# Where a two-block kernel puts its spare matmuls: other filler counts, another order of projection units and of row loads

## The chip, the cores and the metric

The kernel runs on one core of a Trainium2 chip. The metric is the device time of one execution in microseconds (us), lower is better. Three timed runs of the kernel before gave 3281.16, 3286.91 and 3299.04 us, so the median is 3286.91 us. Inputs are float32. Large products are computed from a high and a low part of each operand (three matmuls instead of one), which is why the same tile names occur with H and L.

## The reference

Two transformer blocks run one after the other on a sequence of 1024 tokens of width 1024. The first block has stick-breaking attention (8 heads of 64) beside an RWKV-7 time mix (8 heads of 64), gates, an output projection and a gated feed-forward net. The second has forgetting attention (8 heads), a spatial gate over chunks of 128 tokens, an output projection and a feed-forward net with a short convolution. Cut to what the change touches:

```
# block 1
proj = rms_norm(x) @ w_in                     # q, k, v | r, k, v, lora | gates : 42 units of 128 columns
o_sb = stick_breaking_attention(q, k, v)      # per pair of heads: 8 blocks of 128 queries
o_rw = rwkv7_time_mix(...)                    # per pair of heads: 16 chunks of 64 steps, state carried
# block 2
proj = rmsnorm(h) @ w_in2                     # forget column | q, k, v per pair | u, vg per pair : 21 units
att  = forgetting_attention(q, k, v, log_f)   # softmax(q k^T + c_i - c_j), 8 heads, 8 blocks of queries
sg   = u * (w_spatial @ rmsnorm(vg) + b)      # per pair of groups
```

## The kernel before, in words

Every engine has its own instruction stream, written out in stages A to H, and engines meet only at semaphores. TensorE (PE) is the engine that is busy most. Two stages matter here: B (block 1's projections, attention and time mix) and F (the same for block 2).

In both, the input projection is not done first. It is cut into *pieces*, each of three 128x512 matmuls (line 606), and pieces are put between the small dependent steps of attention and time mix, so that PE has something to do while it would wait. A *unit* is 16 pieces and gives 128 projection columns: a first half (8 pieces) and a second half. `fill(n)` issues the next n pieces on PE. The streams of ScalarE (ACT) and VectorE (DVE) call `fill` with the same counts at their own places: ACT copies the half that was finished **by the previous call** out of PSUM (line 620) and, at a unit's end, makes the high part of the weights two units on (line 301); DVE makes the low part (line 306). SyncE (SP) stores the finished unit to the DRAM tensor u_scratch and loads the weights four units on. The attention later loads its rows back from there. So a call moved on one engine is moved on three, and the total number of pieces is the same wherever they stand.

Stage B runs over four pairs of heads, p = 0 to 3. For each: `start_fill`; turn v (line 1248); 16 attention steps with `att_pieces` each (5 for p = 0, else 4); `lora_fill`; seven `prep_fill` counts between the preparations of the time mix (lines 1238 to 1320); 8 steps of `n_fill`; `inv_fill` (8, 8, 8) beside a triangular inverse that DVE computes; seven single pieces between the quad products; the *chain*, 14 state steps in which PE's product (line 1447) and DVE's update (line 1180) alternate, with `chain_fill` pieces behind each product; then `tail_fill`, in front of and behind the transposes of line 1467 that need DVE's group norm (line 1209). After the last DVE operation of a pair (line 1217) GpSimd (POOL) stores the result, and ACT of the next pair waits for that store before it copies q (line 795), k (line 798) and v (line 800); DVE then splits them (lines 984, 988, 993). All of this must be done before the first product of the attention (line 1262).

Stage F has one forget unit and then `F_UNITS`: for each pair of heads q, k and v (parts 0, 1, 2) and the gate's u and vg (parts 3, 4). 80 pieces stand ahead of its loop. The loop has 64 steps G, 8 for each head; eight steps are a *phase* ph, l is the step in the phase, and `pieces_F` gives the pieces of a step by phase. Phases 1, 3 and 5 are those in which the rows of the next pair are taken up: ACT and DVE at `queries_keys(ph + 1)` and `values(ph + 1)`, PE at `turn_values(ph + 1)` (line 2488), always at l = 2 on PE, right behind the product of G + 3 and ahead of its fill. SP issues the loads of those rows in its loop over units, each behind a wait that the unit's store has landed:

```
e.wait_ge(s_evac, 2 * (NO + u) + (3 if u == 0 else 2))
e.dma_start(u_scr[u, :, 1:S + 1], staged_F[u % 2][:, 1:S + 1])...
if u + 4 < NF: load(u + 4)
...
unit_ready_F(e, u)                      # the store of unit u has landed
(queries_rows, keys_rows, values_rows, gate_rows)[part](p)
```

## Time and profile before

The profiled execution took 3286.91 us, 1.7 us more than its span of 3285.2 us.

| | us or share |
|---|---|
| span | 3285.2 |
| profiled execution | 3286.91 |
| PE busy | 3034.4 (92%) |
| DVE busy | 1635.2 (50%) |
| ACT busy | 1071.7 (33%) |
| POOL busy | 365.2 (11%) |
| mean granted PE clock | 0.96 of full speed |
| stage B, from the first filler to the end of the last pair | about 27 to 1050 |
| stage F, its loop of 64 steps | about 2059 to 2406 |

The chain that ended last gives 81% of the span to PE. PE's matmuls are pipelined and their ends are modelled, so two matmuls that follow each other at 0.23 us are each shown with some 0.39 us; the distance of the starts is what counts. A timeline row reads: start, duration, engine, line, operation, tiles out<-in, count, and in brackets how long the engine had been idle before it and what released it. A PE row without brackets had no idle time ahead of it.

### The profile page before, as it was taken

How to read it: one execution, taken by the hardware profiler on the slowest of the kernel's cores; microseconds unless marked ns; L12 is line 12 of the kernel's file. 1: busy time of each engine (PE TensorE's matmuls, PEld its weight loads, DVE VectorE, ACT ScalarE, POOL GpSimd, SP SyncE). 2: the span in 40 equal slices, each digit the busy share in tenths (PEclk: the TensorE clock that was granted, in tenths of full speed). 3: DMA queues.
4: the chain of work that ended last, by engine and by line, in shares of the span. 5: the costliest groups of instructions: out<-in, count | busy, mean ns of one | idle time of the engine just before them, and what ended most of it. 6: DMA issues, size and time to landing. Idle time of an engine off the chain costs nothing.

```text
span 3285.2 us, 38177 instructions
## 1 busy us (share of the span) xinstructions
PE 3034.4 (92%) x15147; PEld 2486.3 (76%) x15147; DVE 1635.2 (50%) x2124; ACT 1071.7 (33%) x1553; POOL 365.2 (11%) x365
## 2 busy tenths in 40 slices
PE   6889999999979879999999998999987999999996
PEld 5767777777757657888888876788766788888885
DVE  3555575674674453333333345555645455444545
ACT  3531542532532352111111124555743222112212
POOL 2210210200221200000000001333411000000000
PEclk8999999999989889999999999999988999999998
DMA  3222212212222542111111113333234211111112
GB/s 124 77 92 62 82 59 66 90 52 78 86 86 95 185 147 90 45 57 51 38 45 61 48 58 132 102 123 119 101 115 147 71 55 53 38 45 60 48 38 96
DMA packets 218919, 264.31 MB, mean 80 GB/s; under 512 B 11154, under 2 KB 175264, under 8 KB 218800
## 3 DMA queue, kind: packets, MB, share of 16 engines
q1 hardware_dynamic: 199472, 201.41, 19.2%
q0 software_dynamic: 13520, 44.48, 4.0%
q10 hardware_dynamic: 5808, 16.79, 1.8%
q8 instruction: 80, 1.31, 0.2%
q14 instruction: 39, 0.32, 0.0%
HBM read 201.77 MB, written 60.88 MB: 80 GB/s over the span
## 4 chain that ended last, share of the span: by engine, by line
PE 81%; DVE 9%; DMA 3%; ACT 3%; issue 2%; POOL 1%; SPq 0%; ACTq 0%; DVEq 0%
PE PS L321 28%; PE PS L606 19%; PE PS L344 19%; PE PS L1382 2%; PE PS L1348 1%; PE PS L1285 1%; PE PS L1274 1%; PE PS L2556 1%; DMA sb_branch<-u_scratch 1%; PE PS L1764 1%; PE PS L2543 1%; PE PS L1262 1%; PE PS L1441 1%; PE PS L1263 1%; DVE hL L404 1%
## 5 line engine op out<-in xcount | busy, mean ns | idle before, releaser
L606 PE MATMUL PS<-hH,w_H 128*128 128x512 f32 x1072 | 457.1, 426 | 40.0 <-DVE w_L L306 21.6
L606 PE MATMUL PS<-hH,w_L 128*128 128x512 f32 x1072 | 428.8, 400 | 0.0
L606 PE MATMUL PS<-hL,w_H 128*128 128x512 f32 x1072 | 427.5, 399 | 0.0
L321 PE MATMUL PS<-hH,w_H 128*128 128x512 f32 x1344 | 416.1, 391 | 8.9 <-DVE w_L L306 8.9
L321 PE MATMUL PS<-hL,w_H 128*128 128x512 f32 x1344 | 415.3, 390 | 0.0
L321 PE MATMUL PS<-hH,w_L 128*128 128x512 f32 x1344 | 414.8, 390 | 0.0
L306 DVE TENSOR_TENSOR w_L<-w_raw,w_H 128x1024 fp32r<-128x1024 f32 x192 | 239.5, 1249 | 315.5 <-ACT w_H L301 314.1
L1888 DVE TENSOR_TENSOR ffn_sum<-ffn_sum,PS 128x1024 f32<-128x1024 f32 x176 | 214.7, 1220 | 300.7 <-PE PS L344 300.7
L321 PEld LDWEIGHTS PS<-hH,w_H 128*128 128x128 f32 x1344 | 252.1, 188 | 63.6 <-issue 9.7
L321 PEld LDWEIGHTS PS<-hH,w_L 128*128 128x128 f32 x1344 | 253.1, 188 | 53.0
L321 PEld LDWEIGHTS PS<-hL,w_H 128*128 128x128 f32 x1344 | 253.1, 188 | 53.0
L606 PEld LDWEIGHTS PS<-hH,w_H 128*128 128x128 f32 x1072 | 208.9, 195 | 88.2 <-DVE w_L L306 24.0
L606 PEld LDWEIGHTS PS<-hH,w_L 128*128 128x128 f32 x1072 | 206.8, 193 | 47.2
L301 ACT ACTIVATE w_H<-w_raw 128x1024 fp32r<-128x1024 f32 x192 | 201.8, 1052 | 114.8 <-PE PS L344 95.9
L606 PEld LDWEIGHTS PS<-hL,w_H 128*128 128x128 f32 x1072 | 208.3, 194 | 36.3 <-issue 1.7
L344 PE MATMUL PS<-down_H,hidden_H 128*128 128x512 f32 x704 | 221.8, 397 | 13.0 <-issue 11.7
L344 PE MATMUL PS<-down_H,hidden_L 128*128 128x512 f32 x704 | 219.8, 394 | 0.0
L344 PE MATMUL PS<-down_L,hidden_H 128*128 128x512 f32 x704 | 219.1, 393 | 0.0
L1872 ACT ACTIVATE hidden_H<-hidden 128x1024 fp32r<-128x1024 f32 x44 | 46.7, 1060 | 527.7 <-DVE hidden L1933 527.7
L1851 ACT ACTIVATE conv_out<-PS,conv_columns 128x1024 f32<-128x1024 f32 x44 | 53.1, 1207 | 393.0 <-PE PS L321 382.9
L344 PEld LDWEIGHTS PS<-down_H,hidden_H 128*128 128x128 f32 x704 | 132.9, 191 | 43.1 <-issue 12.5
L1896 DVE SCALAR_TENSOR_TENSOR conv_out<-PS,conv_columns,conv_out 128x1023 f32<-128x1023 f32 x44 | 56.4, 1282 | 208.5 <-ACT conv_out L1851 208.5
(395 smaller groups left out, 4548.8 us busy)
## 6 DMA issues: line engine op xcount, KB each, us to landing
w_raw<-in_w_in SPq DMA_DIRECT2D x63, 512.0 KB, 4.2
u_scratch<-unit_staged SPq DMA_DIRECT2D x50, 512.5 KB, 4.6
w_raw<-in_w_up SPq DMA_DIRECT2D x44, 512.0 KB, 3.7
w_raw<-in_w_ffn_gate SPq DMA_DIRECT2D x22, 512.0 KB, 3.7
w_raw<-in_w_ffn_up SPq DMA_DIRECT2D x22, 512.0 KB, 3.7
down_raw<-in_w_ffn_down SPq DMA_DIRECT2D x11, 1024.0 KB, 4.9
down_raw<-in_w_down SPq DMA_DIRECT2D x11, 1024.0 KB, 5.1
u_scratch<-unit_staged_f SPq DMA_DIRECT2D x21, 512.0 KB, 4.2
```

The source lines that it names most:

```text
L301: e.activation(wH[c % 2][:, :, :], raw[c % 2][:, :, :], ACT.Copy).then_inc(s_wH, 1)
L306: e.tensor_tensor(wL[c % 2][:, :, :], raw[c % 2][:, :, :], f32(wH[c % 2][:, :, :]), ALU.subtract).then_inc(s_wL, 1)
L321: mm = e.matmul(PS[:, bank + half, :], w[:, k, :], x[:, k - x0, half * HALF:(half + 1) * HALF], start=(i == 0 and j == 0), stop=(i == len( ...
L344: mm = e.matmul(PS[:, bank + half, :], x[:, k, tok * P:(tok + 1) * P], w[:, half * HALF:(half + 1) * HALF], start=(first and j == 0), stop ...
L404: e.tensor_tensor(hL[:, :, dst], turned(tag, b), f32(hH[:, :, dst]), ALU.subtract)\
L606: mm = e.matmul(PS[:, f.bank(o, half), :], w[:, k0 + k, :], x[:, k, half * HALF:(half + 1) * HALF], start=(k == 0 and j == 0), stop=(k == ...
L1262: e.matmul(z, q, kH[h][:, x0:x1], start=True, stop=False, skip_group_check=True)
L1382: mm = e.matmul(PS[:, 2 + q, blk(j)], lhsT[:, 4 * q + j, :], rhs[:, 4 * q + j, :], start=True, stop=True)
L1851: e.activation(cvo[:, :], bank2(2 * u), ACT.Identity, bias=cvt[:, o + 3:o + 4], scale=cvt[:, o + 2:o + 3]).then_inc(sem(f"{tag}_conv_start ...
L1872: e.activation(hdH[:, j, :], hf[:, :], ACT.Copy).then_inc(sem("hidden_H"), 1)
L1888: e.tensor_tensor(yacc[:, b, :], yacc[:, b, :], bank2(4 + 2 * (b % 2)), ALU.add).then_inc(added, 1)
L1896: e.scalar_tensor_tensor(out=cvo[:, 1:S], in0=x[:, 0:S - 1], scalar=cvt[:, o + 1:o + 2], in1=cvo[:, 1:S], op0=ALU.mult, op1=ALU.add)\
```

## The change

In stage B filler pieces move between places: the start of a pair has 8 instead of 14; the 8 lora pieces of pair 0 go; the first preparation count is 6 instead of 8; the chain has 2 pieces instead of 1 behind each product in pairs 0 to 2; the tail has (4, 4, 0) instead of (7, 3, 0), and (3, 0, 0) instead of (5, 0, 0) in the last pair. In stage F the units of a pair come in the order q, k, v instead of v, q, k; SP loads a pair's q, k and v rows together, once the third unit is stored, instead of each behind its own unit; ACT and DVE do `queries_keys` at l = 1 instead of 2; and the piece counts by phase are (4, 4, 6, 4, 6, 4, 4, 0) instead of (5, 3, 7, 3, 7, 3, 4, 0). The number of pieces is 336 in stage F and 736 in stage B both before and after.

```diff
-        prep_fill = lambda p: (0,) * 7 if p == LAST else (8, 5, 5, 4, 4, 4, 4)
+        prep_fill = lambda p: (0,) * 7 if p == LAST else (6, 5, 5, 4, 4, 4, 4)
...
-        chain_fill = 1
-        start_fill = (8, 6)
-        lora_fill = lambda p: 8 if p == 0 else 0
-        tail_fill = lambda p: (5, 0, 0) if p == LAST else (7, 3, 0)
+        chain_fill = lambda p: 1 if p == LAST else 2
+        tail_fill = lambda p: (3, 0, 0) if p == LAST else (4, 4, 0)
...
             for p in range(NPAIR):
-                for n in start_fill:
-                    fill(n)
+                fill(8)
...
-                fill(lora_fill(p))
                 fill(prep_fill(p)[0])
...
-                    fill(chain_fill)
+                    fill(chain_fill(p))
...
-        F_UNITS = [(part, 0) for part in (2, 0, 1)]
+        F_UNITS = [(part, 0) for part in range(3)]
         for p_ in range(NPAIR):
-            F_UNITS += [(part, p_ + 1) for part in (2, 0, 1) if p_ + 1 < NPAIR] + [(4, p_), (3, p_)]
+            F_UNITS += [(part, p_ + 1) for part in range(3) if p_ + 1 < NPAIR] + [(4, p_), (3, p_)]
...
-        pieces_F = lambda G: (5, 3, 7, 3, 7, 3, 4, 0)[G // NB]
+        pieces_F = lambda G: (4, 4, 6, 4, 6, 4, 4, 0)[G // NB]
...
-            def values_rows(p):
-                if p:
-                    e.wait_ge(sem("v_att_turned"), NPAIR + 2 * p)
-                e.dma_start(vf_F[:, :], u_scr[unit_F(2, p), :, 1:S + 1]).then_inc(sem("v_loaded"), 16)
-
-            def queries_rows(p):
-                if p:
-                    e.wait_ge(sem("qkv_split"), 5 * NPAIR + 3 * (2 * p - 1) + 1)
-                e.dma_start(qn_F[:, :], u_scr[unit_F(0, p), :, 1:S + 1]).then_inc(sem("q_loaded"), 16)
-
-            def keys_rows(p):
+            def attention_rows(p):
                 if p:
                     e.wait_ge(sem("qkv_split"), 5 * NPAIR + 3 * (2 * p - 1) + 2)
+                    e.wait_ge(sem("v_att_turned"), NPAIR + 2 * p)
+                e.dma_start(qn_F[:, :], u_scr[unit_F(0, p), :, 1:S + 1]).then_inc(sem("q_loaded"), 16)
                 for h in range(2):
                     for to in range(2):
                         e.dma_start(kd_F[h][to * HD:(to + 1) * HD, :],
                                     u_scr[unit_F(1, p), h * HD:(h + 1) * HD, 1:S + 1]).then_inc(sem("k_loaded"), 16)
+                e.dma_start(vf_F[:, :], u_scr[unit_F(2, p), :, 1:S + 1]).then_inc(sem("v_loaded"), 16)
...
                 part, p = F_UNITS[u - 1]
-                if part == 3:
+                if part in (2, 3):
                     unit_ready_F(e, u - 1)
-                if part != 4:
                     unit_ready_F(e, u)
-                    (queries_rows, keys_rows, values_rows, gate_rows)[part](p)
+                    (attention_rows if part == 2 else gate_rows)(p)
...
-                if l == 2 and ph + 1 < PH:
-                    queries_keys(ph + 1)
-                    values(ph + 1)
+                if ph + 1 < PH:
+                    if l == 1:
+                        queries_keys(ph + 1)
+                    if l == 2:
+                        values(ph + 1)
```

SP in stage F, units 4 to 6, which are the second pair's, before. A store (L2101), a weight load (L294), then a row load:

```order
L2101 DMA u_scratch<-unit_staged_f 128x1024
L294 DMA w_raw<-in_w_in 128x8x128
L2073 DMA v_rows_f<-u_scratch 128x1024
L2101 DMA u_scratch<-unit_staged_f 128x1024
L294 DMA w_raw<-in_w_in 128x8x128
L2078 DMA q_rows_f<-u_scratch 128x1024
L2101 DMA u_scratch<-unit_staged_f 128x1024
L294 DMA w_raw<-in_w_in 128x8x128
L2085 DMA k_twice_f<-u_scratch 64x1024 x4
```

The same units after the change (the store is L2086):

```order
L2086 DMA u_scratch<-unit_staged_f 128x1024
L294 DMA w_raw<-in_w_in 128x8x128
L2086 DMA u_scratch<-unit_staged_f 128x1024
L294 DMA w_raw<-in_w_in 128x8x128
L2086 DMA u_scratch<-unit_staged_f 128x1024
L294 DMA w_raw<-in_w_in 128x8x128
L2066 DMA q_rows_f<-u_scratch 128x1024
L2069 DMA k_twice_f<-u_scratch 64x1024 x4
L2071 DMA v_rows_f<-u_scratch 128x1024
```

The v and q loads have moved behind the third store, and v is now the last of them.

ACT in the first steps of phase 1, before. L2246 begins a step, L2238 and L2230 are its copies and its exponential, L620 and L301 belong to the filler:

```order
L2230 ACTIVATE prob,denominator<-prob,minus_max 128x384
L620 ACTIVATE unit_staged_f<-PS 128x512
L2246 ACTIVATE o_upper_f<-PS 64x256
L2238 ACTIVATE weights_turned_f<-PS 128x2x128
L2230 ACTIVATE prob,denominator<-prob,minus_max 128x512
L2246 ACTIVATE o_upper_f<-PS 64x256
L2238 ACTIVATE weights_turned_f<-PS 128x3x128
L2230 ACTIVATE prob,denominator<-prob,minus_max 128x640
L2201 ACTIVATE q_stacked_f<-q_rows_f 64x1024
L2203 ACTIVATE k_twice_H_f<-k_twice_f 128x1024
L2210 ACTIVATE v_tok_HL_f<-PS 128x8x64
```

After the change:

```order
L2214 ACTIVATE prob,denominator<-prob,minus_max 128x384
L620 ACTIVATE unit_staged_f<-PS 128x512
L301 ACTIVATE w_H<-w_raw 128x1024
L2230 ACTIVATE o_upper_f<-PS 64x256
L2222 ACTIVATE weights_turned_f<-PS 128x2x128
L2214 ACTIVATE prob,denominator<-prob,minus_max 128x512
L2185 ACTIVATE q_stacked_f<-q_rows_f 64x1024
L2187 ACTIVATE k_twice_H_f<-k_twice_f 128x1024
L2230 ACTIVATE o_upper_f<-PS 64x256
L2222 ACTIVATE weights_turned_f<-PS 128x3x128
L2214 ACTIVATE prob,denominator<-prob,minus_max 128x640
```

The copies of q and k have moved one step forward, ahead of the copies and the exponential of the step l = 2, and a unit now ends in front of the copy of l = 0 (L301 stands behind L620).

## Rows read from the trace of the kernel before

**Rows 1.** Page, part 1: busy time, share of the span, count.
```profile
PE 3034.4 (92%) x15147; PEld 2486.3 (76%) x15147; DVE 1635.2 (50%) x2124; ACT 1071.7 (33%) x1553; POOL 365.2 (11%) x365
```

**Rows 2.** Timeline of a late chain step of pair 0, PE and DVE.
```profile
330.55 0.33 PE L1447 MATMUL PS<-b_inc,g_turned 128*128 128x64 f32 x2
...
331.46 0.33 PE L1447 MATMUL PS<-b_inc,g_turned 128*128 128x64 f32 x2
...
330.92 0.29 DVE L1180 SCALAR_TENSOR_TENSOR b_inc<-PS,exp_l_end,k_inc 128x64 f32<-128x64 f32 x1 [0.64 <-PE PS L1447]
```

**Rows 3.** Timeline from pair 0's tail to pair 1's first attention product.
```profile
342.77 1.09 PE L1467 MATMUL PS<-ident,a_tok_nak_v 128*128 128x128 f32 x8 [0.61 <-DVE a_tok_nak_v L1209]
...
355.32 1.03 PE L1248 MATMUL PS<-ident,v_rows 128*128 128x128 f32 x8
...
358.82 0.45 PE L1262 MATMUL PS<-k_twice_H,q_stacked 128*128 128x128 f32 x1 [2.46 <-DVE v_tok_HL L993]
...
349.82 2.14 ACT L795 ACTIVATE q_stacked<-q_rows 64x1024 fp32r<-64x1024 f32 x2 [2.54 <-DMA o_scratch<-bonus_v]
351.98 2.01 ACT L798 ACTIVATE k_twice_H<-k_twice 128x1024 fp32r<-128x1024 f32 x2
...
354.49 2.36 DVE L988 TENSOR_TENSOR k_twice_L<-k_twice,k_twice_H 128x1024 fp32r<-128x1024 f32 x2
```

**Rows 4.** Timeline behind pair 0's attention, PE and ACT.
```profile
193.32 0.50 PE L606 MATMUL PS<-hH,w_H 128*128 128x512 f32 x1 [3.84 <-ACT unit_staged L620]
...
204.33 3.79 PE L1238 MATMUL PS<-tanh_xw_xa,lora 64*128 64x512 f32 x8 [5.03 <-ACT sigmoid_xg L881]
...
192.67 0.60 ACT L620 ACTIVATE unit_staged<-PS 128x512 f32<-128x512 f32 x1 [9.59 <-DMA o_scratch<-o_att]
193.16 1.05 ACT L301 ACTIVATE w_H<-w_raw 128x1024 fp32r<-128x1024 f32 x1
```

**Rows 5.** Timeline of pair 0's start, ACT's queue and PE.
```profile
80.91 0.34 ACTq L775 DMA_DIRECT2D q_rows<-u_scratch  x1
...
90.88 1.97 PE L1248 MATMUL PS<-ident,v_rows 128*128 128x128 f32 x8 [5.93 <-DMA v_rows<-u_scratch]
```

**Rows 6.** Timeline of pair 1's inverse, PE and DVE.
```profile
508.10 0.50 PE L606 MATMUL PS<-hH,w_H 128*128 128x512 f32 x1 [4.02 <-DVE w_L L306]
...
514.60 0.61 PE L1382 MATMUL PS<-inverse,n_ab_rb 128*128 128x128 f32 x4
...
505.69 1.23 DVE L1134 TENSOR_TENSOR b_tok<-PS,norm_inverse 128x1024 f32<-128x1024 f32 x1
```

**Rows 7.** Windows: us, busy times of PE to POOL, PE clock, DMA.
```profile
508.00:514.00 6.00, 5.90 (x19) 4.70 (x20) 0.05 (x1) 0.00 (x0) 0.00 (x0) 0.72 0.55 177
```

**Rows 8.** Timeline of stage F, start of phase 1: PE, ACT, SP's queue.
```profile
2112.12 0.27 PE L2543 MATMUL PS<-ident,prob 128*128 128x128 f32 x1
...
2119.50 0.71 PE L2488 MATMUL PS<-ident,v_rows_f 64*128 64x64 f32 x8
...
2113.50 0.59 ACT L620 ACTIVATE unit_staged_f<-PS 128x512 f32<-128x512 f32 x1
...
2122.39 1.06 ACT L2203 ACTIVATE k_twice_H_f<-k_twice_f 128x1024 fp32r<-128x1024 f32 x1 [1.22 <-DMA k_twice_f<-u_scratch]
...
2109.10 0.32 SPq L2101 DMA_DIRECT2D u_scratch<-unit_staged_f  x1
...
2114.09 2.37 SPq L2085 DMA_DIRECT2D k_twice_f<-u_scratch  x4
```

**Rows 9.** Timeline of phase 3's first and third step on PE.
```profile
2200.86 0.27 PE L2543 MATMUL PS<-ident,prob 128*128 128x128 f32 x1
...
2209.90 0.71 PE L2488 MATMUL PS<-ident,v_rows_f 64*128 64x64 f32 x8
```

**Rows 10.** Timeline: first product of stage F's loop, and a wait of phase 2.
```profile
2063.29 0.48 PE L2532 MATMUL PS<-k_twice_H_f,q_stacked_f 128*128 128x128 f32 x1 [3.42 <-DVE k_twice_L_f L2335]
...
2168.12 0.50 PE L606 MATMUL PS<-hH,w_H 128*128 128x512 f32 x1 [1.16 <-ACT unit_staged_f L620]
```

More of the change, by code:

```diff
@@ L978, in dve_B @@
             for p in range(NPAIR):
-                for n in start_fill:
-                    fill(n)
+                fill(8)
                 e.wait_ge(sem("qk_H_written"), at(2, p, 4))
@@ L1030, in dve_B @@
                     last_wide(f, fill)
-                fill(lora_fill(p))
                 fill(prep_fill(p)[0])
@@ L1187, in dve_B @@
                         e.tensor_tensor(rt4, b4(4 + j), rt4, ALU.add).then_inc(sem("ru_taken"), 1)
-                    fill(chain_fill)
+                    fill(chain_fill(p))
                 fill(tail_fill(p)[0])
@@ L1232, in pe_B @@
             for p in range(NPAIR):
-                for n in start_fill:
-                    fill(n)
+                fill(8)
                 def wide(bank, lhsT, rhs, rows=slice(0, P)):
@@ L1302, in pe_B @@
                     last_wide(f, fill)
-                fill(lora_fill(p))
                 fill(prep_fill(p)[0])
@@ L1451, in pe_B @@
                         rb_z(c - 1)
-                    fill(chain_fill)
+                    fill(chain_fill(p))
                 e.wait_ge(sem("state_written"), at(NCH - 2, p, NCH - 2))
@@ L2453, in dve_F @@
                     spatial_taken(gate_in[ph])
-                if l == 2 and ph + 1 < PH:
-                    queries_keys(ph + 1)
-                    values(ph + 1)
+                if ph + 1 < PH:
+                    if l == 1:
+                        queries_keys(ph + 1)
+                    if l == 2:
+                        values(ph + 1)
                 if ph in gate_in:
```

## The prediction, as it stood before the changed kernel ran

> **What bounds the kernel now.** I read the page first, then the timeline of PE with its idle times, then the other engines' timelines round each idle time. PE is busy for 92% of the span [rows 1], so the time is PE's work plus the few places where it waits. The change leaves PE's work as it is: 736 pieces in stage B and 336 in stage F, before and after. So I count elapsed time. A piece put where PE never waits costs its full length; one taken from in front of a wait gives back only what makes the end of that wait earlier. The price of a piece: from the transposes at 342.77 to those at 355.32 PE does 17 pieces and 8 transposes of 1.09 us, without a wait [rows 3]: (12.55 - 1.09) / 17 = 0.67; I take 0.68 us.
>
> Is the chain such a dense place? In its late steps PE issues the product at 330.55 and the next at 331.46, 0.91 us apart, with one piece between, and neither has an idle time; DVE waits 0.64 us for PE [rows 2]. So PE already hides DVE's update with one piece. The second finds nothing to cover.
>
> **Stage B, part by part.** I counted pieces from the start of the stage: the change takes 24 out of the three stretches tail plus start (8 each), 6 out of pair 0's start, 10 from behind pair 0's attention (8 lora, 2 preparation), 4 out of the preparations of pairs 1 and 2; it puts 42 into three chains (14 steps each) and 2 into the last attention step of pair 3, where 61 pieces were left before and 63 are now. The 44 added cost 44 x 0.68 = 29.9 us. Against that:
>
> - Tail plus start, three times. DVE's norm, not PE, sets 342.77 (0.61 us of idle): taking 3 pieces from ahead of it gives nothing. Behind it PE would reach the v transposes at 355.32 - 5 x 0.68 = 351.9. But ACT first waits for the stored result until 349.82, copies q and k until 353.99, and only then v; DVE splits k until 356.85, then v (about 1.2) [rows 3]. The product moves from 358.82 to about 358.3. Three times -0.5; longer idle times keep the clock low a little longer, +0.5 each. Sum 0, bounds -3 and +5.
> - Behind pair 0's attention. ACT is held by the store of o_att until 192.67, whatever PE does; PE waits 3.84 us for ACT's copy, then 5.03 for the tanh and sigmoid inputs [rows 4]. With 6 pieces instead of 16 PE is done earlier and waits for the same thing. ACT has one weight split (about 1 us) less ahead: -0.9, bounds -2 and 0.
> - Pair 0's start. ACT issues the q load at 80.91, after the copy that belongs to the second start call; without that call it does so about 4 us earlier. Then the store of v's unit is last. q, k and v (2 MB) took until 90.88, 9.97 us from the first issue [rows 5]. I take v 4.1 us earlier, bounds -6 and -2.5.
> - Preparations of pairs 1 and 2: PE has no idle time there and ACT's and DVE's inputs move with it. 4 x 0.68 = -2.7, bounds -2.7 and 0.
> - The inverse. PE's 24 pieces run beside it, but the low weights of the second next unit are made by DVE only behind it. Pair 1 enters with 367 pieces done, meets a unit it has no weights for after 17, waits 4.02 us, and needs 6.5 us for the last 7 (4.8 at their usual pace) [rows 6]. After the change it enters at 355: 24 pieces end at 379, before 384 where that unit starts. So the quads move from 514.60 to 508.9, and DVE's last input is ready at 506.9: -5.7. Pair 2 repeats it (542 becomes 534; unit boundary at 560): -5.2. Pair 0 moves from 192 to 176, the same place in a unit: nothing. Sum -10.9, bounds -13 and -7.
> - DVE's weight splits now fall into the chain more often, with 0.68 us more cover but over 1 us long, and into the eight n steps of pairs 1 and 2: +1.6, bounds 0 and 4. The last attention step had one piece and some wait: -0.5.
>
> Stage B: 29.9 + 0 - 0.9 - 4.1 - 2.7 - 10.9 + 1.6 - 0.5 = +12.4.
>
> **Stage F.** The fewer pieces in phase 0 (4 a step, not 5) let the third unit of the second pair end with phase 0 instead of one step before its end, and ACT copies it in the first step of phase 1. Take that step's first PE row, 2112.12, as zero. ACT's copy ends at +2.0 (2113.50 + 0.59). The store takes 5.0 us (2109.10 to 2114.09), so SP issues q, four k, v at +7.0. The k loads alone took 8.3 us (2114.09 to 2122.39) [rows 8]; all six together 9.97 [rows 5], plus 1.0 since POOL's 512 KB of c_keys start in the middle (bounds 0 and 3). v lands at +17.9. PE wants it at 2119.50 = +7.4, now with two pieces more in front, +8.75. Wait: 9.1 us; before it was none. v used to be the pair's first unit, loaded long before. Phases 3 and 5 (units 11 and 16) are alike: PE arrives at 9.04 + 1.36 = +10.4 [rows 9], the store I take at 4.4 there: 6.9 each. Sum 22.9, bounds 15 and 31. Behind PE's wait: ACT sits at the k copy, one step earlier than before, so the copies, exponential and DVE work of l = 2 start some 9 us late; PE's 4 pieces after turning v cover that.
>
> At 508 to 514, after 4 us of idle, the granted clock was 0.72 of full speed, a mixture of its levels 1.2 and 2.4 GHz [rows 7], and 7 pieces cost 1.7 us more; I add 2 for each of the three waits, +6, bounds 0 and 9. The Trainium skill, "TensorE: Matmul & The Clock Gate", HAM oscillation, says that a wait for a DMA which lets PE fall idle throttles the next burst to half rate: by that rule the three waits cost more than their length, and the trace agrees.
>
> At the loop's start v is now also last: q, k and v instead of k alone, 9.97 - 8.3 or a little more, on top of a wait of 3.42 [rows 10]: +1.9, bounds 0.5 and 4. Two waits of PE for ACT's copy in phases 2 and 4 (1.16 at 2168.12) [rows 10] go, since ACT's pile at l = 2 loses two copies and phases have 6 pieces for 7: -2.3, bounds -3 and 0.
>
> The Trainium skill, "DMA: Bandwidth & Descriptors", Measured, has 1 MB at 341 GB/s; by that figure 2 MB would be an estimated 6.1 us and the three waits some 12 us shorter in all, a time near 3316. The rows show 9.97 us for them here, so I keep that.
>
> Stage F: 22.9 + 6 + 1.9 - 2.3 = +28.5. All: +40.9 on the profiled execution's 3286.91, which is also the median: 3328.
>
> **Rivals.**
> A, the rows land in time. If store and loads together took under 8.75 - 2.0 = 6.8 us, stage F would gain 2 instead of losing 28: 3286.9 + 12.4 - 0.4 = 3299. For: single row loads of 512 KB are quick. Against: k alone landed 1.2 us late for ACT at l = 2 even when stored a step earlier [rows 8].
> B, the chain's second piece is free, because it fills a gap between product and update that modelled ends hide: -28.6, 3299. Against: the 0.91 us cadence and DVE's 0.64 us wait [rows 2].
> C, faster: PE's own count sets every stretch. Then each piece taken out of a start shortens it by 0.68 (24 + 10 + 6 of them, not 0.5 a stretch), the rows keep pace with PE, and only the inverse (-10.9) and phases 2 and 4 (-2.3) are left: 3274. It decides if the way from DVE's norm over store, ACT copies and DVE splits takes less than 12 pieces, 8.2 us. It takes 358.8 - 343.9 = 14.9 [rows 3].
> D, slower still: while ACT and DVE are held in phases 1, 3 and 5, turned weights of the next step are late too, a second wait of some 4 us each and longer at low clock: 3345. For: both stand in order behind the k copy. Against: PE does its 4 pieces first.
> That the change would not do what it says I exclude: the order of SP's loads shows it.
>
> **How the numbers follow.** Forecast 0.67, A 0.12, B 0.05, C 0.05, D 0.11. About 0.5% (16 us) is what a measurement can tell from no change here. A and B, and most of C, are within it: same 0.17; a little of C and of the forecast's tail: faster 0.03; the forecast and D: slower 0.80. The bounds of the unknown costs, added as if independent, give 3314 to 3342; leaving out A, B and C on one side and half of D on the other, the range is 3306 to 3344.
>
> **What would show it.** In the changed trace: (1) three PE waits of 6 to 10 us on v_rows_f in the third step of phases 1, 3 and 5, with a clock near 0.5 to 0.8 behind; (2) the load of q issued on SP about 5 us behind the store of the v unit; (3) chain steps of 1.6 us without idle, so three chains some 9.5 us longer each; (4) waits ahead of the first attention product (2.46 before) near 5.3, and one of about 17 us for the sigmoid behind pair 0's attention; (5) no wait for w_L behind the inverse in pairs 1 and 2, but one still in pair 0. I am wrong if (1) is missing, or if the chain steps stay below 1.3 us.

## The result

The changed kernel took 3343.19 us, median of 4 runs (3335.13 to 3343.66), against 3286.43 for the kernel before on the same chip: a ratio of 1.0162 with a 95% interval of 1.0129 to 1.0194. It is 57 us slower. The forecast was 3328 with a range of 3306 to 3344; the sign is right, the forecast is 15 us too low, and the time lies 0.8 us inside the range's upper end.

The profiled execution took 3347.95 us, 4.8 us above the median of its kernel, so its trace is some 5 us too long against 3343. Page, part 1, of the changed kernel: busy time and share of each engine, as [rows 1].

```profile
PE 3051.1 (91%) x15147; PEld 2502.2 (75%) x15147; DVE 1633.9 (49%) x2124; ACT 1073.1 (32%) x1553; POOL 360.7 (11%) x365
```

PE has the same 15147 matmuls. Its busy time is 17 us longer, though it does the same work: those are matmuls at a lower clock. The rest of the 61 us by which the span grew is waiting.

**Stage F.** PE's timeline of the changed kernel at the loop's start and in phases 1, 3 and 5, then SP's queue, POOL's load and ACT's two copies of phase 1, to be read beside [rows 8, 9, 10]:

```profile
2088.99 1.08 PE L2476 MATMUL PS<-ident,v_rows_f 64*128 64x64 f32 x8 [6.31 <-DMA v_rows_f<-u_scratch]
...
2153.82 1.09 PE L2476 MATMUL PS<-ident,v_rows_f 64*128 64x64 f32 x8 [11.49 <-DMA v_rows_f<-u_scratch]
...
2253.92 1.09 PE L2476 MATMUL PS<-ident,v_rows_f 64*128 64x64 f32 x8 [9.04 <-DMA v_rows_f<-u_scratch]
...
2354.95 1.09 PE L2476 MATMUL PS<-ident,v_rows_f 64*128 64x64 f32 x8 [10.49 <-DMA v_rows_f<-u_scratch]
...
2133.51 0.27 PE L2531 MATMUL PS<-ident,prob 128*128 128x128 f32 x1
...
2135.50 0.32 SPq L2086 DMA_DIRECT2D u_scratch<-unit_staged_f  x1
...
2139.89 0.32 SPq L2066 DMA_DIRECT2D q_rows_f<-u_scratch  x1
2140.26 3.25 SPq L2069 DMA_DIRECT2D k_twice_f<-u_scratch  x4
2143.56 0.58 SPq L2071 DMA_DIRECT2D v_rows_f<-u_scratch  x1
...
2139.04 0.59 POOL L2141 DMA_DIRECT2D c_keys<-c_scratch  x1
...
2148.21 1.06 ACT L2185 ACTIVATE q_stacked_f<-q_rows_f 64x1024 fp32r<-64x1024 f32 x1 [9.44 <-DMA q_rows_f<-u_scratch]
2152.76 1.06 ACT L2187 ACTIVATE k_twice_H_f<-k_twice_f 128x1024 fp32r<-128x1024 f32 x1 [3.49 <-DMA k_twice_f<-u_scratch]
```

The three waits are 11.49, 9.04 and 10.49 us, 31.0 together, where there was none. Take phase 1's first row, 2133.51, as zero: the store is issued at +2.0, lands 4.39 us later at +6.4, and v lands at +20.3, 13.9 us behind q's issue. PE wanted v at 2142.33, +8.8. The rows land in the order q, k, v: ACT stood in front of the q and k copies for 12.9 us, and PE's row follows right behind the second.

Windows of the same place (us, busy times of PE to POOL, granted PE clock, DMA share, GB/s):

```profile
2142.00:2154.00 12.00, 0.51 (x6) 0.36 (x5) 1.37 (x2) 2.28 (x3) 0.00 (x0) 0.68 0.82 200
2154.00:2160.00 6.00, 6.00 (x20) 4.82 (x20) 4.05 (x9) 2.49 (x6) 3.29 (x2) 0.50 0.00 0
2160.00:2175.00 15.00, 15.00 (x88) 12.81 (x88) 8.80 (x21) 8.22 (x17) 6.76 (x4) 1.00 0.23 71
```

Behind the wait PE works for 6 us at the lower level, 1.2 GHz (0.50), and gets through half of what it would: 3 us more on top of the wait. The 8 us behind each of the three waits:

```profile
2154.00:2162.00 8.00, 8.00 (x33) 6.51 (x33) 4.75 (x11) 3.79 (x9) 3.44 (x2) 0.62 0.00 0
2254.00:2262.00 8.00, 8.00 (x35) 6.54 (x36) 5.28 (x11) 4.33 (x10) 5.07 (x5) 0.69 0.22 74
2355.00:2363.00 8.00, 8.00 (x33) 6.47 (x33) 4.41 (x11) 3.45 (x9) 5.06 (x5) 0.60 0.20 75
```

A granted clock of 0.62, 0.69 and 0.60 takes 3.0, 2.5 and 3.2 us out of them, 8.7 together; in the kernel before, the 8 us from 2120, 2210 and 2300 all have 1.00. By the Trainium skill, "TensorE: Matmul & The Clock Gate", HAM oscillation, a wait for a DMA that lets PE fall idle throttles the burst behind it; by that rule, the trace agrees.

**Stage B.** A late chain step of the changed kernel, PE and DVE, against [rows 2]:

```profile
335.19 0.33 PE L1439 MATMUL PS<-b_inc,g_turned 128*128 128x64 f32 x2
...
336.81 0.33 PE L1439 MATMUL PS<-b_inc,g_turned 128*128 128x64 f32 x2
...
335.56 0.28 DVE L1174 SCALAR_TENSOR_TENSOR b_inc<-PS,exp_l_end,k_inc 128x64 f32<-128x64 f32 x1 [1.33 <-PE PS L1439]
```

The product comes every 1.62 us instead of 0.91, and DVE's wait for PE has grown from 0.64 to 1.33 us: the second piece covers nothing and is simply added, 0.7 us. From pair 0's tail to pair 1's first product, against [rows 3]:

```profile
351.82 1.09 PE L1459 MATMUL PS<-ident,a_tok_nak_v 128*128 128x128 f32 x8 [2.63 <-DVE a_tok_nak_v L1203]
...
368.30 0.45 PE L1255 MATMUL PS<-k_twice_H,q_stacked 128*128 128x128 f32 x1 [6.33 <-DVE v_tok_HL L988]
...
359.96 2.14 ACT L792 ACTIVATE q_stacked<-q_rows 64x1024 fp32r<-64x1024 f32 x2 [4.78 <-DMA o_scratch<-bonus_v]
```

Three pieces are gone from ahead of the transposes and five from behind them, and this stretch takes 16.5 us, hardly other than before (342.77 to 358.82 was 16.05). All eight came back as waiting: 2.63 for 0.61, 6.33 for 2.46. In pairs 2 and 3 the stretch is 15.6 and 16.2 us, and the wait at its end only 3.87 and 3.21, because the pieces ahead of it ran slowly behind the transposes' own wait: the granted clock was 0.72 from 592 to 598.

At the end of stage B the changed trace is 23.4 us behind (last chain at 1038.15 for 1014.72); through stages C to E it stays there; the other 37.5 us come from stage F on: 39.5 up to the last product of its loop, less 1.9 behind it, where nothing was changed.

### The profile page after: what moved, and what is told of

It reads as the page before. It is cut to its first block, busy times and chain, and to the rows that moved or that the text cites. A ratio compares the mean times of both kernels' runs of the same rounds, so it can differ in the third digit from the quotient of the medians.

```text
span 3346.1 us, 38174 instructions
## 1 busy us (share of the span) xinstructions
PE 3051.1 (91%) x15147; PEld 2502.2 (75%) x15147; DVE 1633.9 (49%) x2124; ACT 1073.1 (32%) x1553; POOL 360.7 (11%) x365
## 4 chain that ended last, share of the span: by engine, by line
PE 81%; DVE 8%; DMA 5%; ACT 3%; issue 2%; POOL 1%; SPq 1%; ACTq 0%; DVEq 0%
PE PS L321 27%; PE PS L606 20%; PE PS L344 19%; PE PS L1374 2%; DMA v_rows_f<-u_scratch 1%; PE PS L1340 1%; PE PS L1278 1%; PE PS L2544 1%; PE PS L1267 1%; DMA sb_branch<-u_scratch 1%; PE PS L2531 1%; PE PS L1756 1%; DMA u_scratch<-unit_staged_f 1%; PE PS L1255 1%; PE PS L1433 1%
## 5 line engine op out<-in xcount | busy, mean ns | idle before, releaser
L306 DVE TENSOR_TENSOR w_L<-w_raw,w_H 128x1024 fp32r<-128x1024 f32 x192 | 238.3, 1242 | 307.9 <-ACT w_H L301 306.0
L606 PEld LDWEIGHTS PS<-hH,w_H 128*128 128x128 f32 x1072 | 211.9, 198 | 70.0 <-DVE w_L L306 11.2
L301 ACT ACTIVATE w_H<-w_raw 128x1024 fp32r<-128x1024 f32 x192 | 201.7, 1051 | 112.0 <-PE PS L344 102.0
L344 PEld LDWEIGHTS PS<-down_H,hidden_H 128*128 128x128 f32 x704 | 132.9, 191 | 43.0 <-issue 12.5
```

Of the source, the lines that this page charges most:

```text
L301: e.activation(wH[c % 2][:, :, :], raw[c % 2][:, :, :], ACT.Copy).then_inc(s_wH, 1)
L306: e.tensor_tensor(wL[c % 2][:, :, :], raw[c % 2][:, :, :], f32(wH[c % 2][:, :, :]), ALU.subtract).then_inc(s_wL, 1)
L344: mm = e.matmul(PS[:, bank + half, :], x[:, k, tok * P:(tok + 1) * P], w[:, half * HALF:(half + 1) * HALF], start=(first and j == 0), stop ...
L606: mm = e.matmul(PS[:, f.bank(o, half), :], w[:, k0 + k, :], x[:, k, half * HALF:(half + 1) * HALF], start=(k == 0 and j == 0), stop=(k == ...
```

## Experiments

**One stage at a time.** b_only has the changed stage B and the old stage F, f_only the reverse. Against the changed kernel, b_only undoes every edit of stage F, beginning with

```diff
-        pieces_F = lambda G: (4, 4, 6, 4, 6, 4, 4, 0)[G // NB]
+        pieces_F = lambda G: (5, 3, 7, 3, 7, 3, 4, 0)[G // NB]
```

and f_only undoes every edit of stage B, beginning with

```diff
-        prep_fill = lambda p: (0,) * 7 if p == LAST else (6, 5, 5, 4, 4, 4, 4)
+        prep_fill = lambda p: (0,) * 7 if p == LAST else (8, 5, 5, 4, 4, 4, 4)
```

> Stage B as changed, stage F as before. In the changed kernel's trace the end of stage B lies 23.4 us later than before, and I hold some 7 us of that for a clock that happened to be low in that one execution (a late start of the fast clock ahead of pair 0, 2.5 us, and about 5 us around the inverses of pairs 0 and 1). Theory (the moved pieces cost 0.68 us each, waits give little back, the clock is chance): 3299 to 3306. Rival 1 (the low clock belongs to the change, since longer idle times cause it): 3308 to 3313. Rival 2 (the gain of the inverses outweighs it): below 3292.

Measured: 3308.22, ratio 1.0063 (1.0050 to 1.0076), 21.7 us slower. The range of the theory, 3299 to 3306, was missed, and that of rival 1, 3308 to 3313, just met; the interval, 3303 to 3311, reaches into both.

> Stage F as changed, stage B as before. Theory (three waits of PE for v_rows_f of 9 to 11.5 us, low clock behind each, 3.6 us more at the loop's start): +35 to +40, 3322 to 3326, and with the cost of stage B alone it adds up to the changed kernel's 3343. Rival (the two stages disturb each other, through the clock or the weights' loads): the two costs miss the sum by more than 6 us.

Measured: 3319.21, ratio 1.0097 (1.0083 to 1.0112), 32.7 us slower. The time is 3 us under the theory's range. The two runs make 54.5 of the 56.8 us: no interaction shows beyond the noise, and both stages were priced too low in the prediction, stage B by 9 us and stage F by 4.

**Stage F taken apart.** f_rows is f_only with the old counts and with the copies at l = 2: only the order of units and the joint load are new.

```diff
-        pieces_F = lambda G: (4, 4, 6, 4, 6, 4, 4, 0)[G // NB]
+        pieces_F = lambda G: (5, 3, 7, 3, 7, 3, 4, 0)[G // NB]
...
-                if ph + 1 < PH:
-                    if l == 1:
-                        queries_keys(ph + 1)
-                    if l == 2:
-                        values(ph + 1)
+                if l == 2 and ph + 1 < PH:
+                    queries_keys(ph + 1)
+                    values(ph + 1)
```

> Kernel before with only the unit order q, k, v and the joint loads; piece counts and the place of the q and k copies as before. The third unit then ends one step earlier than in the changed kernel, so the loads start some 5 us earlier, and PE turns v at the same step. Theory (the joint load of 2 MB takes 13 to 14 us from its first issue and v is its last part): a wait for v_rows_f of 7 to 9 us in phases 1, 3 and 5 and +24 to +32, 3311 to 3319. Rival (the counts and the earlier copies did the harm, the joint load is harmless): within 5 us of before.

Measured: 3294.88, ratio 1.0032 (1.0021 to 1.0042), 8.4 us slower: a clear miss of mine. The waits for v in f_rows:

```profile
2061.68 1.03 PE L2480 MATMUL PS<-ident,v_rows_f 64*128 64x64 f32 x8 [5.03 <-DMA v_rows_f<-u_scratch]
...
2124.94 1.08 PE L2480 MATMUL PS<-ident,v_rows_f 64*128 64x64 f32 x8 [5.53 <-DMA v_rows_f<-u_scratch]
...
2217.34 0.68 PE L2480 MATMUL PS<-ident,v_rows_f 64*128 64x64 f32 x8 [0.71 <-DMA v_rows_f<-u_scratch]
```

The third unit is stored one step earlier than in the changed kernel, at 2108.95 and 2201.49, and v lands 11.2 us behind q's issue in both phases. In phase 3 that is nearly enough, and in phase 5 there is no wait over 0.7 us.

f_counts is the other half: the old order and the separate loads, with the changed counts and the copies at l = 1. Against the kernel before:

```diff
-        pieces_F = lambda G: (5, 3, 7, 3, 7, 3, 4, 0)[G // NB]
+        pieces_F = lambda G: (4, 4, 6, 4, 6, 4, 4, 0)[G // NB]
...
-                if l == 2 and ph + 1 < PH:
-                    queries_keys(ph + 1)
-                    values(ph + 1)
+                if ph + 1 < PH:
+                    if l == 1:
+                        queries_keys(ph + 1)
+                    if l == 2:
+                        values(ph + 1)
```

> Stage B is the one before. In stage F only the piece counts (4, 4, 6, 4, 6, 4, 4, 0) and the place of queries_keys (l = 1) are the changed ones; the units keep the order v, q, k and each is loaded behind its own store. Theory: v is there long before, so no wait for v_rows_f. k's loads (8.3 us behind a store of some 4.4 to 5) land about 15 us into the phase; ACT and DVE sit at k's copy, and PE waits for the turned weights of the next step instead, 3 to 6 us each in phases 1, 3 and 5: 3296 to 3305. Rival 1: the counts alone are the harm, joint load or not: as f_only, 3315 or more. Rival 2: nothing is late without the joint load: 3283 to 3290.

Measured: 3304.08, ratio 1.0066 (1.0046 to 1.0086), 18.5 us slower, as the theory had it. v is there; ACT stands at k's copy, and PE waits for the turned weights behind it (ACT, then PE, of f_counts):

```profile
2119.16 1.06 ACT L2203 ACTIVATE k_twice_H_f<-k_twice_f 128x1024 fp32r<-128x1024 f32 x1 [10.01 <-DMA k_twice_f<-u_scratch]
...
2122.64 1.01 PE L2560 MATMUL PS<-weights_turned_f,v_tok_HL_f 128*128 128x256 f32 x3 [7.26 <-DVE weights_turned_f L2379]
```

The same wait is 5.33 and 4.88 us in phases 3 and 5. So the larger part of stage F's harm is that the third unit's rows are stored a step later and wanted, by ACT, a step earlier (the two were not tried apart): 18.5 us even without the joint load. The joint load alone costs 8.4, and the two together 5.8 more than their sum, 32.7.

**Which row comes last.** after_v_first is the changed kernel with v's load ahead of q's and k's.

```diff
+                e.dma_start(vf_F[:, :], u_scr[unit_F(2, p), :, 1:S + 1]).then_inc(sem("v_loaded"), 16)
                 e.dma_start(qn_F[:, :], u_scr[unit_F(0, p), :, 1:S + 1]).then_inc(sem("q_loaded"), 16)
...
-                e.dma_start(vf_F[:, :], u_scr[unit_F(2, p), :, 1:S + 1]).then_inc(sem("v_loaded"), 16)
```

> The changed kernel, except that SP issues v's load ahead of q's and k's in attention_rows. Theory: v lands 5 to 7 us earlier and its waits fall from 9.0 to 11.5 us to 3 to 6; but k lands last, ACT and DVE stand at its copy as long as before, and PE waits for turned weights one step later instead: the total gains 0 to 8 us on the changed kernel, 3335 to 3343. Rival: the wait for v is all of the harm, and what is behind it is covered: 3322 to 3330.

Measured: 3340.89, ratio 1.0173 (1.0156 to 1.0190); the changed kernel's ratio is 1.0162, so no difference can be told. Phase 1 of after_v_first on PE:

```profile
2144.62 0.69 PE L2476 MATMUL PS<-ident,v_rows_f 64*128 64x64 f32 x8 [3.69 <-DMA v_rows_f<-u_scratch]
...
2153.88 1.01 PE L2544 MATMUL PS<-weights_turned_f,v_tok_HL_f 128*128 128x256 f32 x3 [4.04 <-DVE weights_turned_f L2363]
```

In phases 3 and 5 0.55 and 0.35 us are left of v's wait, and the turned weights are 7.30 and 8.17 us late. The wait moved from v to k, which is rival D's mechanism; in the changed kernel it is hidden behind v's.

**Why the joint load took longer than thought.** after_keys_late is the changed kernel with the c_keys load of POOL moved behind the joint load.

```diff
-                if l == 1 and ph and ph + 1 < PH:
+                if l == 4 and ph and ph + 1 < PH:
```

> The changed kernel, except that POOL issues the c_keys loads (512 KB) at l = 4 instead of l = 1 of their phases, behind the joint row loads instead of beside them. Theory: the sizes that the prediction missed (13.2 to 14.6 us from first issue to v, against 9.97 at pair 0's start) come from what else is on the DMA engines; without c_keys each of the three waits is 2 to 3 us shorter: 3334 to 3338. Rival: the joint load takes that long by itself: no change, 3341 to 3345, and the waits stay at 9 to 11.5 us.

Measured: 3337.62, ratio 1.0151 (1.0129 to 1.0174). This lies in the theory's range, but the times alone can't tell it from the changed kernel; the waits can. SP and PE in phase 1:

```profile
2141.52 0.32 SPq L2066 DMA_DIRECT2D q_rows_f<-u_scratch  x1
...
2153.09 1.09 PE L2476 MATMUL PS<-ident,v_rows_f 64*128 64x64 f32 x8 [9.22 <-DMA v_rows_f<-u_scratch]
```

From q's issue to v there are 11.6 us, and 11.3 in the other two phases; in the changed kernel 13.9, 13.3 and 14.7. The waits are 9.22, 7.23 and 6.91, 23.4 for 31.0.

**Pair 0's start.** b_store_alone is b_only, but ACT issues pair 0's q and k loads only when the store of v's unit has landed.

```diff
-                unit_ready(e, unit_q(p, 0))
+                unit_ready(e, unit_q(p, 2 if p == 0 else 0))
```

> b_only, except that ACT issues none of pair 0's q, k and v loads before the store of v's unit has landed (in b_only q and k are issued beside that store, which then takes 8.3 us, as long as from the store to v's issue before the change). Theory: store and loads share the DMA engines, so pulling q and k forward by 4 us bought nothing, and holding them back costs next to nothing: the store alone lands after 4 to 5.5 us, the joint loads take about 10 from there, and the first attention product stays within 1 us of b_only's 19.9 us behind the copy of v's unit: 3306 to 3310. Rival: the early loads did buy their 4 us and lost it elsewhere: the product comes 3 to 4 us later, 3311 to 3314.

Measured: 3310.06, ratio 1.0059 (1.0042 to 1.0076), as b_only. ACT's queue and PE in b_store_alone:

```profile
78.54 0.34 ACTq L773 DMA_DIRECT2D q_rows<-u_scratch  x1
78.92 2.61 ACTq L777 DMA_DIRECT2D k_twice<-u_scratch  x4
81.57 0.60 ACTq L780 DMA_DIRECT2D v_rows<-u_scratch  x1
...
94.37 0.44 PE L1255 MATMUL PS<-k_twice_H,q_stacked 128*128 128x128 f32 x1 [2.46 <-DVE v_tok_HL L988]
```

The store, issued at 74.17, now lands in 4.4 us (b_only 7.7, the changed kernel 8.4), and the first product is 20.8 us behind the copy of v's unit (73.55), against 19.9 in b_only and 18.6 to 19.6 in the three other profiles with that start. Holding two loads back by 4 us cost 0.9 us against b_only and 1.5 against the mean of the four: issuing them early had bought little of its 4 us.

**The inverse, without the rest.** align is the kernel before with four pieces of pair 2's chain moved to pair 0's last preparation, so that the second units meet their low weights in time; nothing else is changed.

```diff
-        prep_fill = lambda p: (0,) * 7 if p == LAST else (8, 5, 5, 4, 4, 4, 4)
+        prep_fill = lambda p: (0,) * 7 if p == LAST else (8, 5, 5, 4, 4, 4, 8 if p == 0 else 4)
...
-        chain_fill = 1
+        chain_fill = lambda p, c: 0 if p == 2 and c <= 4 else 1
```

> Kernel before with 4 filler pieces moved: from the first four chain steps of pair 2 to the last preparation count of pair 0. Pairs 0, 1 and 2 then enter the inverse with 196, 371 and 546 pieces done, 4, 3 and 2 pieces into a unit instead of 0, 15 and 14. Theory (PE can issue all 24 pieces beside the inverse if a unit began 1 to 8 pieces ago, since the weights two units on are split only behind it): no wait for w_L there in pairs 0 to 2 (4.36, 4.02 and 3.37 us before), 12 us of waits and up to 5 us of low clock saved, 3270 to 3276. Rival 1 (the pieces end earlier, but then PE waits as long for DVE's inverse): within 4 us of before. Rival 2 (the gain in the changed kernel's pair 2 came from another part of the change): within 4 us of before and the waits for w_L still there.

Measured: 3278.64, ratio 0.9987 (0.9974 to 1.0000): the gain is smaller than the theory's, and the range 3270 to 3276 was missed. Pair 1's inverse in the kernel before (its head; its end is in [rows 6]), then in align:

```profile
488.65 3.79 PE L1369 MATMUL PS<-v_tok_rw,n_ak_rk 128*128 128x64 f32 x32 [1.11 <-ACT k_tok L923]
```

```profile
485.93 3.79 PE L1369 MATMUL PS<-v_tok_rw,n_ak_rk 128*128 128x64 f32 x32 [1.11 <-ACT k_tok L923]
...
505.95 1.28 PE L1382 MATMUL PS<-inverse,n_ab_rb 128*128 128x128 f32 x10
```

20.02 us between these two rows, against 25.95 before (488.65 to 514.60). The wait of 4.02 us for w_L and the slow pieces behind it are gone. All three inverses together are 15.8 us shorter in its profile. A third of that is paid back at the tails: from the last chain product of pair 1 to pair 2's first attention product it takes 29.8 us for 25.5, and 1.0 more one pair earlier. Pair 1's tail in align, DVE and PE:

```profile
559.47 1.23 DVE L306 TENSOR_TENSOR w_L<-w_raw,w_H 128x1024 fp32r<-128x1024 f32 x1 [2.04 <-ACT w_H L301]
560.61 1.41 DVE L1192 TENSOR_REDUCE y_sums<-PS 128x8 f32<-128x512 f32 x2
...
567.87 1.92 PE L1467 MATMUL PS<-ident,a_tok_nak_v 128*128 128x128 f32 x8 [2.23 <-DVE a_tok_nak_v L1209]
...
586.57 0.30 PE L1262 MATMUL PS<-k_twice_H,q_stacked 128*128 128x128 f32 x1 [3.48 <-DVE v_tok_HL L993]
```

With the unit boundary four pieces further on, DVE's weight split (L306) stands ahead of the group norm (from L1192), ACT's copy of a filler half ahead of its copy of q (576.80 and 578.24), and PE waits 2.23 and 3.48 us there, for 0.60 and 2.47 before.

align_lora also takes one piece out of each of pair 0's last six preparations and puts the six in front of the wait for the sigmoid's inputs.

```diff
+        prep_fill = lambda p: (0,) * 7 if p == LAST else (8, 4, 4, 3, 3, 3, 7) if p == 0 else (8, 5, 5, 4, 4, 4, 4)
...
                 fill(lora_fill(p))
+                fill(6 if p == 0 else 0)
```

> align (four pieces of pair 2's chain steps 1 to 4 moved to pair 0's last preparation, so that three inverses find their weights ready), and besides, in pair 0, one piece out of each of the last six preparations put in front of the wait for the sigmoid's inputs, where PE is idle for some 4 to 5 us. Theory: the six pieces are free there and cost 0.68 us each where they were: 4 us less than align, 3272 to 3277. Rival: the preparations wait for ACT and DVE once PE's pieces are gone from between them, and nothing is gained: 3277 to 3282.

Measured: 3274.88, ratio 0.9968 (0.9947 to 0.9989). From pair 0's first product to the row with the 32 matmuls ahead of its inverse it takes 158.6 us, align 162.4: 3.7 of the 4.1 us.

> The same kernel as align_lora, for a narrower interval. Theory: 3272 to 3277, a ratio of 0.996 to 0.998 with an interval that leaves 1 out. Rival: what was measured there was chance, 3279 to 3284.

Measured: 3276.68, ratio 0.9968 (0.9952 to 0.9983). This version beats the kernel before by 0.3%, and so the changed kernel too.

## Why the prediction came out as it did

The forecast was some 15 us too low: 9.3 in stage B and 4.2 in stage F by the two runs apart, and 2.3 by which these do not add up to the whole. That the time still fell inside the range, by 0.8 us, is in part luck: the interval of the ratio alone reaches some 10 us to either side.

Most of the signs named came: chain steps of 1.62 us without idle time, q issued 4.4 us behind the store, 16.95 us of waiting for the sigmoid's inputs, no wait for w_L in pairs 1 and 2 but one of 1.58 us in pair 0. The three waits for v were longer than "6 to 10" in two cases of three. The waits ahead of the first attention product, "near 5.3", were 6.33, 3.87 and 3.21. And one sum is off: forecast and D make 0.78 and not 0.80.

For stage B there are five profiles with the changed stage (after, b_only, after_v_first, after_keys_late, b_store_alone) and four with the old one and its old counts (before, f_only, f_rows, f_counts). In the table its steps are differences of the means, from the starts of PE's rows. The 29.9 us for 44 pieces are split: 28.6 for the 42 in the chains and 1.4 for the two in pair 3's last attention step.

| step | predicted | measured |
|---|---|---|
| three chains | +28.6 (and most of 1.6) | +30.2 |
| tail plus start, three times | 0 | +0.4 |
| pair 0's start | -4.1 | -0.6 (+1.1 with the +1.7 that stage A adds ahead of it) |
| first product to inverse, pair 0 | -0.9 | +0.2 |
| the same, pairs 1 and 2 | -2.7 | -0.1 |
| the same, pair 3 | +0.9 (+1.4 - 0.5) | +0.7 |
| three inverses | -10.9 | -8.2 |
| stage B | +12.4 | +24.2 in the profiles, 21.7 in time (b_only) |
| three waits for v | 22.9 | 31.0 (after) |
| loop start | +1.9 | +3.5 (after), +2.3 (mean of five profiles with the joint load) |
| waits of phases 2 and 4 | -2.3 | -2.3 (after) |
| clock behind the waits | +6 | +8.7 (after) |
| all else from stage F on | 0 | -3.4, what is left of 37.5 (after) |

**Chains and tails: right.** From the first chain product to the tail's transposes it takes 38.9 us in pairs 0 and 1 for 29.2, 14 pieces at 0.69. Rival B is out, by the cadence and DVE's wait above. Rival C is out: it needed the eight pieces taken from each tail and start to shorten the way, and the way from the transposes to the first product stayed the same within 0.5 us in the changed kernel (within 1.0 in the means); the pieces came back as waits and as pieces at a lower clock.

**Pair 0's start: the step that failed in stage B.** The prediction moved q's issue 4.1 us forward and let v follow. q was indeed issued early, beside the store of v's unit. SP's store and ACT's queue in the changed kernel:

```profile
78.28 0.34 SPq L646 DMA_DIRECT2D u_scratch<-unit_staged  x1
...
77.75 0.34 ACTq L773 DMA_DIRECT2D q_rows<-u_scratch  x1
...
86.64 0.33 ACTq L780 DMA_DIRECT2D v_rows<-u_scratch  x1
...
92.81 1.97 PE L1241 MATMUL PS<-ident,v_rows 128*128 128x128 f32 x8 [9.44 <-DMA v_rows<-u_scratch]
```

v's load can't go before that store has landed, and with q's and k's loads beside it this took 8.36 us. In the kernel before, the same store was issued at 75.77 and v's load at 84.10, 8.33 us: there the queue was held by ACT's copy and the k issues, here by the store. From the copy of v's unit to the first product it is 20.2 us before and 19.6 after; the 4.1 was 0.6. The text had noted that the store of v's unit would be last, and did not follow it. b_store_alone shows it from the other side: of the 3.4 to 4.0 us that the store gains when it runs alone, nothing reaches the first product. The +1.7 in the table is stage A's, where the change moves nothing: the unit that starts at 51.58 before starts at 53.96 in the changed profile, but at 53.96 in align_lora too and at 51.45 in b_store_alone. It varies between profiles.

**Pair 0's way to its inverse: 1.1 us off.** Up to the end of the wait for the sigmoid's inputs it takes 0.4 us less, where the text said 0.9; behind that wait, 16.95 us for 5.03 before, it takes 0.6 more.

**Preparations: the clock took what the edit gave.** PE had no idle time there before and has none now, so two pieces fewer should save 1.36 us a pair. The granted clock from 6 to 12 us behind the first attention product of pair 1, in the kernel before, in f_only (which has the old stage B) and in b_only:

```profile
365.00:371.00 6.00, 6.00 (x31) 5.01 (x30) 3.13 (x5) 2.69 (x7) 1.28 (x2) 0.97 0.59 177
```

```profile
365.20:371.20 6.00, 6.00 (x22) 4.78 (x22) 2.92 (x5) 2.79 (x7) 0.64 (x1) 0.68 0.57 174
```

```profile
374.00:380.00 6.00, 6.00 (x22) 4.77 (x22) 1.47 (x4) 1.41 (x5) 0.64 (x1) 0.67 0.00 0
```

At 0.67 these 6 us do what 4 do at full speed, where before they did 5.8: 1.8 us, more than the two pieces. Compared at the same clock, the edit did give something. From that product to the 32 matmuls ahead of the inverse it is 130.3 us in b_only (0.67) for 131.5 in f_only (0.68), and 128.7 in the changed kernel (0.93) for 129.8 before (0.97): 1.1 to 1.2 us less each time. In pair 2 it is 0.2 to 0.4 less at the same clock, and why not more is open. Four of the five profiles with the changed stage B have 0.67 to 0.80 in pair 1's window, one has 0.93; with the old one f_only has 0.68, the others 0.95 to 0.98. The wait ahead is 6.1 to 6.8 us in the former and 2.5 in the latter, so the longer wait may well be what keeps the clock low, but f_only shows the low clock without it. I had put 0.5 us a pair on it, and inside the sum of the tails.

**The inverse: right mechanism, eaten in part by the clock.** All waits for w_L in pairs 1 and 2 are gone, and align measures the step by itself: -5.9 in pair 1 (predicted -5.7), -5.3 in pair 2 (-5.2). In the five changed profiles it was -2.6 and -4.2, since the matmuls at its head ran at a low clock, in pair 1 in all five and in pair 2 in two. Pair 1 of the changed kernel:

```profile
497.03 6.47 PE L1361 MATMUL PS<-v_tok_rw,n_ak_rk 128*128 128x64 f32 x32 [1.11 <-ACT k_tok L919]
```

These 32 matmuls take 3.79 us in pair 1 of all four profiles with the old stage B and of align, and 4.86 to 6.47 in the five with the changed one. In pair 0 the old stage has it too (5.37 in f_rows), but in pair 1 it goes with the change; what brings the clock down there is not shown. Pair 0's apparent gain of 2.7 (27.81 to 25.11) is no gain either: f_rows and f_counts, with the old stage B, have 25.13 and 25.10.

In the profiles stage B is 11.8 us above its forecast: 3.5 from pair 0's start, 2.7 from the inverses, 2.6 from the preparations, 1.1 from pair 0's way to its inverse, 1.7 from stage A and 0.2 from the rest. In time b_only is 9.3 above it.

**Stage F: the mechanism right in each link, two terms too small.** SP's order, the store (4.4 us for 5.0, and 4.3 for 4.4) and PE's arrival (+8.8 for +8.75) came as written. The joint load had been put at 9.97 + 1.0. It took 13.9, 13.3 and 14.7 us. after_keys_late splits that: 11.3 to 11.6 are the six loads by themselves, for which I had taken the 9.97 us of pair 0's start, and 2.0 to 3.4 are c_keys, for which I had 1.0 (f_only, with c_keys in place, has 14.1, 13.4 and 12.6, so the share of c_keys is uncertain by 2 us). That is 8.9 us over three phases, of which the quicker stores gave 0.8 back: 31.0 for 22.9. The bounds, 15 and 31 us for the three waits, just held. The loop's start varies: from the third unit's store to the first product it takes 17.7 us in the changed kernel and 15.9 to 16.8 in the four other profiles with the joint load, for 14.1 to 14.8 without it. The clock behind the waits cost 8.7 us for 6. The +8.1, +1.6 and +2.7 are more than the 9.0 by which 37.5 is above 28.5. Of the 3.4 that came back, 1.9 lie behind the loop, where b_only too is 2.0 us quicker than the kernel before, so they belong to no edit of stage F. The Trainium skill, "DMA: Bandwidth & Descriptors", Measured, has 1 MB at 341 GB/s for loads issued from GpSimd, by which 2 MB would be an estimated 6.1 us; these loads, issued from SP and ACT, took some 10 us at best, and the measurement decides.

**Rivals.** A is out by the waits themselves. D named 3345, close to what came, but not by its way: there is no second wait of PE in phases 1, 3 and 5 in the changed trace. It appears only where v is put first or comes early (after_v_first, f_counts).

**What stays open.** It is open what c_keys (512 KB) costs a joint load, and by what. It was issued 0.85 us ahead of q in phase 1 and 0.6 us behind it in phases 3 and 5, and cost 2 to 3 us. In f_rows it is issued 1.6 us behind q (2115.36 and 2113.76), and v still lands in 11.2 us; in phase 1 of after_v_first it is issued 1.4 us ahead of v, and the last row lands in 11.3. The order of issue may matter, but wasn't tried alone. And the clock of stage B moves a stretch by up to 4.5 us between profiles of unchanged code (from the 32 matmuls of pair 0 to those of pair 1: 234.0, 235.5, 231.0 and 231.5), so single terms of 1 to 2 us in the table aren't certain.

## What to carry to other kernels

Work moved under a recurrence is only free while the other engine's update still outlasts it; look whether that engine already waits before a second piece is added. When a load is pulled forward, follow the last transfer in its group back to the store that it depends on: here the group and that store ran side by side, and the end moved by 0.6 us for 4.1. A load that is merged with others lands with the last of them, so price it by all the bytes in flight, other queues' too, and by the lower clock behind each wait it makes.

## What the runs showed of the hardware

- In pair 0's start the store of one unit (512 KB) landed in 4.4 us with no row load beside it, and in 7.7 to 8.4 us beside the q and k loads; the time from the copy of v's unit to the first product was 20.8 us in the first case and 18.6 to 19.9 in the second.
- q, four k and v loads, 2 MB, issued from one queue, took 10.0 us (kernel before) and 11.4 us (b_store_alone) from the first issue to the last landing in pair 0's start, 10.6 to 12.5 at the start of stage F's loop and 11.2 to 11.6 in its phases (f_rows, after_keys_late). With a 512 KB load of another queue issued within 0.9 us of the first, v as the last of them landed in 12.6 to 14.7 us (changed kernel and f_only).
- After a wait of 11.5 us PE ran for 6 us at 1.2 GHz (granted clock 0.50). After waits of 6.1 to 6.8 us the clock was 0.67 to 0.93 of full speed 6 to 12 us behind the wait; after waits of 2.5 us it was 0.95 to 0.98 in three profiles and 0.68 in a fourth.
